# First loads reordered with a six-feature lead, the final norm's sums row by row, and new planner durations, in a two-layer transformer block on eight cores

## The diff under test

The loads at the start are issued in a new order: `x` of tile 0 beside `wmod`, whose scale and shift blocks alternate and are finished in two halves; then on POOL `wab` 0 and 1, `x` of tile 1 in four parts, `wab` 2 and 3, `x` of tile 2 in two parts, `wab` 4 and 5. Six feature blocks go through tile 0, with the norms of tiles 1 and 2 recorded between them. POOL takes no part in the first norms. At the end the sums of the last three tiles are recorded row by row, a tiny `Ln` stands before the last row, and outputs are stored two rows at a time. The planner gets other durations, a finer granule, and no longer holds a candidate back by the 1.28 us of a table switch when it chooses.

```diff
-GR = 64
+GR = 32
@@ op, dma: durations (us) and latency
-            dur = 0.18 + n / 1200.0 + (0.1 if cost == "affine" else 0.0)
+            dur = 0.18 + n / 1200.0 + (0.2 if cost == "affine" else 0.0)
-            dur = 0.08 + n / 1000.0 if cost == "psum" else 0.06 + n / 1100.0
-            if cost == "bf":
-                dur = 0.06 + n / 1500.0
+            dur = 0.13 + n / 1400.0 if cost == "bf" else 0.18 + n / 1000.0
-            dur = 0.1 + n / 470.0
-        self.recs.append(Rec(eng, "op", fn, reads, writes, order, dur, 0.12, table, None, 0, acq))
+            dur = 0.15 + n / 430.0
+        self.recs.append(Rec(eng, "op", fn, reads, writes, order, dur, 0.15, table, None, 0, acq))
-        dur = 0.55 if eng == "pool" else 0.1
+        dur = 0.55
@@ arrange
                     t = max(t, ready[i], teng[e])
-                    if r.table and table[0] != r.table:
-                        t += 1.28
...
                 t, i, got = min((c for c in cand if c[0] <= lim), key=lambda c: c[1])
+                if recs[i].table and table[0] != recs[i].table:
+                    t += 1.28
@@ build
+        wab_s += [at_x(o, BF16, [2, 8, 128]) for o in (93440, 85248, 89344)]
-        def x_load(c0, n, reads=()):
-            v = hT.at(slice(None), slice(c0, c0 + n))
-            S.dma("sp", "x%d" % c0, v.ap, xT[:, :, c0:c0 + n], reads=reads, writes=[v], nbytes=4096 * n)
+        def x_load(c0, n, reads=(), eng="sp", parts=1):
+            m = 8 // parts
+            for i in range(parts):
+                v = hT.at(slice(m * i, m * i + m), slice(c0, c0 + n))
+                S.dma(eng, "x%d_%d" % (c0, i), v.ap, xT[:, m * i:m * i + m, c0:c0 + n], reads=reads, writes=[v], nbytes=512 * n * m)
@@ mod_group becomes mod_first
+            for c in range(8):
+                steps += [lambda c=c: chunk(1, c), lambda c=c: chunk(0, c)]
+                if c % 4 == 3:
+                    steps.append(lambda c=c: finish(c // 4))
@@ apply_steps
-                S.op("pool" if split and k % 2 else eng, lambda e: e.tensor_tensor(x.ap, h.ap, r.ap, ALU.mult),
-                     reads=[h, r], writes=[x], n=m, order=[o])
+                S.op("dve", lambda e: e.tensor_tensor(x.ap, h.ap, r.ap, ALU.mult), reads=[h, r], writes=[x], n=m, order=[o])
@@ in_steps
-                if lead and j < 3:
+                if j < lead:
                     if j == 0:
-                        for i in range(3):
-                            one(i, *tiles[0])
-                        for i in range(3):
+                        load_to(lead - 1)
+                        interleave([lambda i=i: one(i, *tiles[0]) for i in range(lead)], mid)
+                        for i in range(lead):
                             for t in tiles[1:]:
                                 one(i, *t)
@@ ffn
+                    load_to(1)
+                    x_load(512, 512, eng="pool", parts=4)
+                    load_to(3)
+                    x_load(1024, 256, eng="pool", parts=2)
+                    load_to(5)
+                    first, mid[:] = mid[:17], mid[17:]
@@ the end
+        def final_tail(tiles):
+            rows = [rstd_steps(c0, n, ns=i) for i, (c0, n) in enumerate(tiles)]
+            for k in range(8):
+                for r in rows:
+                    r[k]()
+                if k == 6:
...
+                    S.op("act", lambda e: e.activation(epsb.ap[:, 1:2], epsb.ap[:, 0:1], AF.Ln),
...
+            for i, (c0, n) in enumerate(tiles):
+                rows[i][8]()
+                for k in range(0, 8, 2):
...
+                    S.dma("sp", "of%d" % (x + 4), outT[:, k:k + 2, c0:c0 + n], o.ap, reads=[o], nbytes=1024 * n)
-        pre = (mod_tasks(0, [1, 0], pre_s, "wp", (5, 4)) + [lambda: mod_derive(0, 0, "A")]
-               + [lambda: x_load(512, 512, reads=[pre_s[0].at()]), lambda: x_load(1024, 256, reads=[pre_s[3].at()])])
+        pre = mod_first(0, pre_s)
-        ffn(0, 0, 0, [(0, 1280), (1280, 1280)], lead=True, extra=extra, pre=pre, tail_side=lambda: mix_head(0))
+        ffn(0, 0, 0, [(0, 1280), (1280, 1280)], lead=6, extra=extra, pre=pre, tail_side=lambda: mix_head(0))
-        for t in final_tasks([(1024, 512), (1536, 256), (1792, 256)], tail=True):
-            t()
+        final_tail([(1024, 512), (1536, 256), (1792, 256)])
```

More of the change, by code:

```diff
@@ L503, in build @@
                 (at_x(0, F32, [512]), at_x(2048, BF16, [512]), at_x(3072, F32, [512]))]
-        stage = [at_x(o, F32, [512]) for o in list(range(8192, 20480, 2048)) + list(range(20480, 28672, 2048))]
+        stage = [at_x(8192 + 4096 * i, F32, [2, 512]) for i in range(3)] + [at_x(20480 + 2048 * i, F32, [2, 256]) for i in range(8)]
         WIN = at_x(0, BF16, [8, 1280])
@@ L572, in mod_load, with mod_first, chunk @@
             S.dma("sp", "gn%d" % par, gn_l[par].at().ap, gains[l], writes=[gn_l[par].at()])
-        def mod_group(l, m, slots, name, cands=(6, 7)):
+        def mod_first(l, slots):
             par = l % 2
-            bk = banks(cands)
+            bks = {1: banks([5]), 0: banks([4])}
             steps = []
[L580 to L586, removed]
+            def chunk(m, c):
+                w = slots[2 * c + (1 - m)].at()
+                S.dma("pool", "wp%d" % (2 * c + 1 - m), w.ap, wmod[8 * m + c].rearrange("p (k c) -> p k c", k=8), writes=[w], nbytes=524288)
+                o = bks[m].v(0, 2 * c, 2 * c + 2)
@@ L587, in chunk @@
                 S.mm(lambda: [(o.ap, w.ap[:, k, :], sc.ap[:, k, :], k == 0, k == 7) for k in range(8)],
                      reads=[w, sc.at()], writes=[o], dur=0.5)
[L590 to L593, removed]
-                for t in range(2):
-                    S.op("dve", lambda e, t=t: e.tensor_tensor(mr.ap[:, :, t], pm.ap.rearrange("p (m t) -> p m t", t=2)[:, :, t], bmv.ap, ALU.add),
-                         reads=[pm, bmv], writes=[mr], n=8)
@@ L598, in mod_group, with finish @@
-            return [lambda c=c: chunk(c) for c in range(8)] + [finish]
-        def mod_derive(l, i, what="both"):
+            def finish(h):
+                cs = slice(4 * h, 4 * h + 4)
+                for m in (1, 0):
+                    pm = bks[m].v(0, 8 * h, 8 * h + 8)
+                    mr = modraw_l[par].at(slice(8 * m + 4 * h, 8 * m + 4 * h + 4))
+                    bmv = bm_l[par].at(slice(8 * m + 4 * h, 8 * m + 4 * h + 4))
+                    for t in range(2):
+                        S.op("dve", lambda e, t=t, pm=pm, mr=mr, bmv=bmv: e.tensor_tensor(
+                            mr.ap[:, :, t], pm.ap.rearrange("p (m t) -> p m t", t=2)[:, :, t], bmv.ap, ALU.add),
+                            reads=[pm, bmv], writes=[mr], n=8)
+                scale, am, gn = modraw_l[par].at(slice(8 + 4 * h, 12 + 4 * h)), Amod_l[par].at(0, cs), gn_l[par].at(0, cs)
+                S.op("dve", lambda e: e.tensor_scalar(am.ap, scale.ap, 1.0, None, ALU.add), reads=[scale], writes=[am], n=16)
+                for t in range(2):
+                    S.op("dve", lambda e, t=t: e.tensor_tensor(am.ap[:, :, t], am.ap[:, :, t], gn.ap, ALU.mult),
+                         reads=[am, gn], writes=[am], n=8)
@@ L601, in mod_derive @@
+            for c in range(8):
+                steps += [lambda c=c: chunk(1, c), lambda c=c: chunk(0, c)]
+                if c % 4 == 3:
+                    steps.append(lambda c=c: finish(c // 4))
+            return steps
+        def mod_derive(l, i, scales=True):
             par = l % 2
@@ L604, in mod_derive @@
             am, ga, gn = Amod_l[par].at(i), gate_l[par].at(i), gn_l[par].at(i)
-            if what in ("both", "A"):
+            if scales:
                 S.op("dve", lambda e: e.tensor_scalar(am.ap, scale.ap, 1.0, None, ALU.add), reads=[scale], writes=[am], n=16)
@@ L609, in mod_derive @@
                          reads=[am, gn], writes=[am], n=8)
[L610 to L618, removed]
+            S.op("dve", lambda e: e.tensor_scalar(ga.ap, gt.ap, 0.5 if i != 1 else 1.0, None, ALU.mult),
+                 reads=[gt], writes=[ga], n=16)
         def cond_rows():
@@ L685, in rstd_steps, with apply_steps @@
             return [lambda k=k: step(k) for k in range(8)] + [fin]
-        def apply_steps(c0, n, i_norm, dst, eng="dve", ns=0, split=False):
+        def apply_steps(c0, n, i_norm, dst, ns=0):
             par = curp["par"]
@@ L695, in step, with norm_steps @@
                 h, r, x, o = hT.at(k, slice(a, a + m)), rstd.at(slice(off, off + m)), tmp().v(m), dst(k, off, m)
-                S.op("pool" if split and k % 2 else eng, lambda e: e.tensor_tensor(x.ap, h.ap, r.ap, ALU.mult),
-                     reads=[h, r], writes=[x], n=m, order=[o])
[L698 to L704, removed]
+                S.op("dve", lambda e: e.tensor_tensor(x.ap, h.ap, r.ap, ALU.mult), reads=[h, r], writes=[x], n=m, order=[o])
+                mr, am = modraw.at(sh0 + k, slice(t, t + 1)), Amod.at(i_norm, k, slice(t, t + 1))
```

(64 more changed lines are left out.)

## The program it belongs to

```python
def rmsnorm(x, g):
    return x * lax.rsqrt(jnp.mean(x * x, axis=-1, keepdims=True) + EPS) * g
def norm_modulate(x, g, shift, scale):
    return rmsnorm(x, g) * (1 + scale) + shift
def swiglu(n, w_in, w_out):                 # D 1024, D_FF 2816
    a, b = jnp.split(n @ w_in, 2, axis=-1)
    return (jax.nn.silu(a) * b) @ w_out
for l in range(2):                          # mx: 9 modulation vectors, silu(c) @ w_mod + b_mod
    h = h + 0.5 * mx[2] * swiglu(norm_modulate(h, g1, mx[0], mx[1]), w1_in, w1_out)
    h = h + mx[5] * mix(norm_modulate(h, g2, mx[3], mx[4]))      # pooling and windowed attention
    h = h + 0.5 * mx[8] * swiglu(norm_modulate(h, g3, mx[6], mx[7]), w2_in, w2_out)
return rmsnorm(h, norm_final)
```

## Where the time went without the edit

| what | value |
|---|---|
| time, median of 3 (lowest to highest) | 2764.15 us (2760.69 to 2764.8) |
| profiled execution, its own time | 2760.1 us |
| span of its slowest core (of all: 2747.7 to 2758.5) | 2758.5 us |
| PE, DVE, ACT, POOL busy | 2603.2, 1302.2, 894.3, 391.1 us |
| chain that ended last, by engine | PE 85%, DVE 5%, issue 4%, DMA 3%, ACT 2% |
| idle PE before line 353, largest releaser | 97.5 us, the `wmod` loads 17.6 us |
| loads at the start | `x` 2048, 2048 and 1024 KB; `wmod` 16 of 256 KB; `wab` 512 KB each |

### Its profile

One profiled execution on the slowest core, in us unless ns is written; L12 is line 12 of the kernel. 1 busy time (PEld: TensorE's weight loads), 2 busy tenths in 40 slices (PEclk: granted clock), 3 DMA queues, 4 the chain that ended last, 5 costly groups with the idle time before them and its releaser, 6 DMA issues.

```text
span 2758.5 us, 43664 instructions; the slowest of 8 cores (2747.7 to 2758.5 us)
## 1 busy us (share of the span) xinstructions
PE 2603.2 (94%) x15354; PEld 1354.1 (49%) x15354; DVE 1302.2 (47%) x2302; ACT 894.3 (32%) x1481; POOL 391.1 (14%) x540
## 2 busy tenths in 40 slices
PE   1989999998899999999999999999978999999996
PEld 0445555554343455555555555555543344446664
DVE  3573379225856698249443223322267562133324
ACT  3323222104577413121333112211147662123211
POOL 3110011001730021002000000000044300000000
PEclk9999999999999999999999999999999999999998
DMA  8783368441002297339632433253510214443723
GB/s 169 156 132 70 69 104 136 75 89 23 24 14 53 54 146 129 70 74 150 105 66 45 83 62 57 45 91 70 99 26 9 58 30 69 77 76 69 146 50 100
DMA packets 74254, 218.56 MB, mean 79 GB/s; under 512 B 8756, under 2 KB 12340, under 8 KB 73528
## 3 DMA queue, kind: packets, MB, share of 16 engines
q0 software_dynamic: 57600, 186.93, 40.2%
q1 hardware_dynamic: 16440, 28.83, 3.4%
HBM read 394.26 MB, written 8.39 MB: 146 GB/s over the span
## 4 chain that ended last, share of the span: by engine, by line
PE 85%; DVE 5%; issue 4%; DMA 3%; ACT 2%; POOL 0%; DVEq 0%; ACTq 0%; SPq 0%; POOLq 0%
PE ps L353 77%; PE ps L351 8%; DMA arena<-xT 2%; DVE arena L696 1%; DVE arena L675 1%; ACT arena L703 1%; DMA outT<-arena 0%; DVE arena L640 0%; ACT arena L1010 0%; DVE arena L1040 0%; DMA arena<-wab 0%; ACT arena L1038 0%; DVE arena L700 0%; DVE arena L1125 0%; DVE arena L887 0%
## 5 line engine op out<-in xcount | busy, mean ns | idle before, releaser
L353 PE MATMUL ps<-arena 128*128 128x512 bf16 (+6 forms) x13519 | 2531.6, 337 | 97.5 <-DMA arena<-wmod 17.6
L353 PEld LDWEIGHTS ps<-arena 128*128 128x128 bf16 (+2 forms) x13519 | 1221.9, 98 | 1221.1 <-issue 226.1
L351 PE MATMUL ps<-arena 128*128 128x512 bf16 (+5 forms) x1835 | 619.5, 349 | 40.8 <-DVE arena L675 34.5
L759 DVE TENSOR_TENSOR arena<-arena,ps 128x512 bf16<-128x512 f32 (+2 forms) x506 | 292.9, 582 | 725.6 <-PE ps L351 678.5
L757 ACT ACTIVATE arena<-ps 128x512 f32<-128x512 f32 (+2 forms) x506 | 258.4, 512 | 1030.7 <-PE ps L351 814.6
L716 DVE SCALAR_TENSOR_TENSOR arena<-ps,arena 128x512 f32<-128x512 f32 (+3 forms) x296 | 176.3, 608 | 417.1 <-PE ps L351 416.2
L640 DVE SCALAR_TENSOR_TENSOR arena<-arena 128x1024 bf16<-128x1024 bf16 x256 | 312.6, 1223 | 27.5 <-ACT arena L624 10.6
L670 ACT ACTIVATE arena<-arena 128x512 f32<-128x512 f32 (+3 forms) x272 | 148.5, 555 | 470.8 <-DVE arena L716 353.4
L351 PEld LDWEIGHTS ps<-arena 128*128 128x128 bf16 (+2 forms) x1835 | 178.8, 99 | 166.0 <-issue 51.9
L361 POOL DMA_DIRECT2D arena<-wab x176 | 93.1, 531 | 1021.3 <-PE ps L351 1017.2
L675 DVE TENSOR_TENSOR arena<-arena 128x512 f32<-128x512 f32 (+6 forms) x266 | 175.6, 662 | 105.5 <-ACT arena L670 83.3
(11 more groups left out here) (39 smaller groups left out, 334.8 us busy)
## 6 DMA issues: line engine op xcount, KB each, us to landing
arena<-wab POOLq DMA_DIRECT2D x176, 512.0 KB, 5.5
arena<-wo POOLq DMA_DIRECT2D x64, 704.0 KB, 6.4
arena<-wmodT POOLq DMA_DIRECT2D x128, 256.0 KB, 5.7
outT<-arena SPq DMA_DIRECT2D x24, 256.0 KB, 2.8
arena<-xT SPq DMA_DIRECT2D x2, 2560.0 KB, 21.3
arena<-win POOLq DMA_DIRECT2D x8, 640.0 KB, 12.0
arena<-xT SPq DMA_DIRECT2D x2, 2048.0 KB, 29.4
arena<-wmod POOLq DMA_DIRECT2D x16, 256.0 KB, 21.2
```

The lines of the kernel that those rows point to most:

```text
L351: self.ops["pe"].append(lambda e, o=o, l=l, r=r, st=st, sp=sp: e.matmul(o, l, r, start=st, stop=sp).then_inc(h, 1))
L353: self.ops["pe"].append(lambda e, o=o, l=l, r=r, st=st, sp=sp: e.matmul(o, l, r, start=st, stop=sp))
L759: S.op("dve", lambda e, b=bs[1], sa=sa, g=g: e.tensor_tensor(g.ap, sa.ap, b.ap, ALU.mult), reads=[sa, bs[1]], writes=[g], n=n, cost="psum")
```

## Expected

TensorE was taken to bound the kernel, busy 94% of the span, with most idle time at the two ends. Gains of 18 + 5 + 4 = 27 us, with the planner at zero, gave 2737 us, range 2720 to 2754 us.

## Measured

Change in run time: -1.6%.

| | before | after |
|---|---|---|
| time of undisturbed executions | 2762.42 us, median of 4 | 2717.19 and 2717.57 us |
| profiled execution, its own time | 2760.1 us | 2717.19 us |
| span of its slowest core (of all) | 2758.5 us (2747.7 to 2758.5) | 2715.2 us (2706.7 to 2715.2) |
| PE, DVE, ACT, POOL busy | 2603.2, 1302.2, 894.3, 391.1 us | 2582.1, 1290.1, 912.9, 381.2 us |
| chain, by engine | PE 85%, DVE 5%, issue 4%, DMA 3% | PE 89%, DVE 3%, issue 3%, DMA 2% |

The ratio of the times is 0.9836, with a 95% interval of 0.9813 to 0.986: 45 us faster.

A forecast was written before the change was run, and what follows sets the result against it.

The forecast's parts named there:

- the earlier first matmul: At the start, the first FFN matmul was expected near 48 us instead of 65.86 us, a gain of 18 us.
- fewer stalls: After the start, 5 us counted as saved of the stalls, with 8.6 us of idle TensorE from 110 to 260 us.
- the x of tile 0 lands only at 45.9 us: At the start, this load and the 20 us norm behind it were said to hold the first FFN matmul until 65.86 us.
- the sharing: At the start, 3 MB of x for tiles 1 and 2 share transfers of some 209 GB/s with tile 0's x.
- the slow norm: Tile 0's norm takes 20 us, expected some 17 us with sums starting before wmod completes and without POOL's slow multiplications.
- an earlier start is kept: The 18 us by which the first FFN matmul comes earlier were counted in full as a gain in the kernel's time.
- these 21 us: Six blocks of tile 0 give about 21 us of matmuls, in which tiles 1 and 2 can land and be normed.
- The planner's zero: Planner order between the two ends, including the second mixing's 29 us of idle TensorE: effect zero, give or take ten.
- The feared side: Table switches no longer held back double the two mixing stretches' idle time by some 50 us, ending near 2787 us.
- The end: After the last residual, sums by rows shrink the wait before the first output multiplication to about 4 us; 4 us gain counted.
- the output multiplications of three tiles then bound VectorE: At the end, once sums go by rows, these multiplications limit the gain, so only 4 us is counted.
- the wait from 2731.55 us: At the end, the last residual was put at 2731.55 us and the chain's first output multiplication at 2742.06 us.

## Review

### Why the prediction was wrong

The kernel became 45 us faster (2762.4 to 2717.4 us) where 27 us were forecast, with a range that ended 3 us above the measured time.

**The main cause.** The first 22 feature blocks of the first FFN are finished 27.4 us earlier (273.5 us before, 246.1 us after, means over the cores), two thirds of the 41.8 us by which the mean span fell. It takes two things together: the x of tiles 1 and 2 moved behind the first weights, which lets tile 0 start early, and the lead of six blocks, which keeps TensorE busy until tiles 1 and 2 are normed. The lead is the larger part: with three blocks ahead (and the weight slices of three instead of six loaded ahead), and everything else as changed, that point came at 265.2 us and the kernel took 2733.2 us; with only the x of tiles 1 and 2 put back into the first transfers it came at 254.3 us and the kernel took 2722.1 us.

**The start: the size nearly right, the reasons not.** The forecast gave 18 us to the earlier first matmul and 5 us to fewer stalls, 23 us together. The first matmul did come 21.2 us earlier (65.86 to 44.63 us, core to core).

The first step that failed is the cause of the late start: "the x of tile 0 lands only at 45.9 us". The load that landed then was issued second and is the x of tile 1. The x of tile 0 landed at 22.1 us before, at 23.4 us after, and at 24.1 us with the other x put back beside it, so it was never what tile 0 waited for. Tile 0 waited for its shift and scale. The last `wmod` block landed at 45.0 us, later than the 39.6 us of the changed kernel, as 3 MB of x shared the transfers. Its product was done only at 55.3 us, since the planner had put the sum of tile 1's norm ahead of it on TensorE, and that sum had to wait 20.49 us for tile 1. Then the rest of the norm took 10.6 us, against 4.5 us in the changed kernel. These three differences, 5.4, 9.8 and 6.1 us, are the 21.2 us. The forecast saw the sharing and the slow norm, but not the wait on TensorE, and that its 48 us for the first matmul came near the 44.63 us is in part luck. What of the 6.1 us is due to taking POOL out of the norm, and what to finishing scale and shift in halves, was not run apart: the new planner alone shortened that stretch from 10.6 to 7.6 us.

The second step that failed is that an earlier start is kept. With the x of tiles 1 and 2 put back, the first matmul came 18 us later, yet the kernel lost only 4.7 us, since the next stage then ran without a stall in 186.1 us instead of 194.9. With three blocks ahead the start was as early as in the changed kernel and the next stage took 214.2 us, more than the 200.6 us of before: nearly all of the early start was lost again. Over the first 46 us the transfers bring 175 GB/s in the changed kernel and 186 GB/s with that x put back, so the new order changes which load lands first and not how fast they come; six blocks of tile 0, about 21 us of matmuls, are what covers the arrival and the norms of tiles 1 and 2. The forecast saw these 21 us, but counted only 5 us for the stalls.

**The planner's zero.** The forecast put the new order's effect at zero, give or take ten. The new planner in the old kernel, alone, brought 15 us (2762.9 to 2748.1 us, ratio 0.9953, interval 0.9936 to 0.9971). This was the largest mis-sized term: of the 41.8 us of mean span, the start and the stage behind it gave 27.4 us where 23 us were counted, the end 7.0 us where 4 us were counted, and everything between some 7 us where nothing was counted. With only the durations put back, the changed kernel took 2724.7 and 2726.7 us, 7 to 9 us more. The new durations shorten the second mixing from 269.3 to 261.7 us and the first from 285.6 to 282.5 us, and lengthen the second FFN's first segment from 196.1 to 201.6 us. In the second mixing TensorE waited 10.4 us for a copy out of PSUM with the old durations and 1.6 us with the new. The profile before could have told that the old ones were off: 512 columns on POOL were planned at 1.19 us and took some 1.35 us, an add on VectorE at 0.53 us and took 0.70 us. Which of the durations does it was not run apart.

**The feared side.** More table switches did come, 34 instead of 24 loads of 1.28 us, but the mixing stages grew shorter and not longer, and with the old rule put back alone (26 loads) the kernel took 2717.3 to 2718.7 us, the same. The Trainium skill, "ScalarE: Activation LUTs", section "What ACT_TABLE_LOAD costs", puts a switch at about 2.66 us with its drain, an estimate of 21 us for the eight loads between these two kernels. The trace agrees on the load itself (1283 ns). The equal times show that the eight loads cost nothing in sum, not that none was waited for: with the old rule the first FFN's first segment took 7.3 us more and two later stages together 6.1 us less.

**The end.** Forecast 4 us, measured 7.0 us (23.8 to 16.8 us from the last residual), and 23.4 us again with the old final norm put back alone. The mechanism was right: the sums of the last tile came behind those of the tile before it. The step that was mis-sized is "the output multiplications of three tiles then bound VectorE". They did so before as well: all 24, 11.8 us, already stood behind the last sum. So the whole earlier start of that block, 2.1 us behind the last FFN matmul instead of 8.2 us (2697.96 to 2700.01 us, and 2733.85 to 2742.06 us), was gained, and the rest is a slightly quicker finish. The forecast also counted the wait from 2731.55 us, which is the last residual but one; the last one begins at 2734.75 us.

### What to carry to other kernels

A chain of waits names a load by its tensor and not by its tile: look up when it was issued before calling it the one that holds the start, and look at what stands ahead of the waiting work in the engine's order. When a start is brought forward, count what must land and be computed before the engine can run without a stop, not its first instruction: here 18 us of a later start cost 5 us, and a lead too short gave back nearly all of an early one. Give the first engine enough work on the first tile to cover the arrival of the next. Where a planner orders the instructions, compare its assumed durations with the profile's means first: here 0.16 us on POOL and 0.17 us on VectorE per instruction were off, and the new durations were worth 7 to 9 us.

### What the runs showed of the hardware

A wait of TensorE can cost more than its length: behind a wait of 6.2 us the granted clock was 0.50 for the following 5.4 us (measured with three blocks ahead), and in the changed kernel the seven matmuls behind a wait of 4.13 us took 3.19 us instead of 1.67 us. The Trainium skill, "TensorE: Matmul & The Clock Gate", Part 1, says that the gate knows only half and full rate, 1.2 and 2.4 GHz; the windows that lie within one stretch agree, with 0.50 and 1.00.

Loads issued by SP slow loads issued by POOL: the last of 16 `wmod` blocks, issued by POOL at 9.5 us, landed at 39.6 us when the 3 MB of x for tiles 1 and 2 stood behind it on POOL, and at 48.2 us when SP issued this x beside it. The Trainium skill, "DMA: Bandwidth & Descriptors", section "Issuing engines are not separate DMA queues", says that transfers of all issuing engines interleave on the same 16 DMA engines; the trace agrees: in the kernel before, `wmod` on POOL and x on SP were under way together from 20 to 40 us, and both shared 209 GB/s.

Two things stay open: why the second FFN's first segment loses 5 us under the new durations (in the changed kernel TensorE waits 6.9 us for a weight slice there), and why the first mixing takes some 3 us more where the first 22 blocks were finished at 246 us (282.5 us) than where they were finished at 253 us or later (279 to 280 us).
